# Where the bfloat16 weight copies of an encoder layer are written from, and two projection weights loaded in eight parts

## The diff under test

Every copy is now written from an on-chip buffer. A table (AT) says for each chunk and block in which pass its copy is written. Copies of layer 0 are stored from WGU and WD when these hold them: eight chunks in pass 0, thirteen and all of WD in pass 1, one in pass 3. Copies of layer 1 are in part stored from WGU and WD in pass 4 (eight chunks, one block); the rest (fourteen chunks and nine block parts, in passes 1, 3 and 5) are cast into XS, the float32 buffer for input rows, viewed as bfloat16, and stored from there by SyncE's queue a little later. A pass whose copy is there loads bfloat16. WIN and WOUT are loaded in eight parts each, spread over pass 0 and pass 1, and the tables, the pooling constants and the last gain move.

```diff
+AT = {
+    "gu0": (1, 1, 1, 1, 0, 0, 0, 1, 0, 0, 0, 1, 0, 1, 1, 1, 0, 1, 1, 3, 1, 1),
+    "gu1": (3, 4, 4, 1, 3, 3, 3, 3, 3, 3, 5, 3, 4, 3, 3, 4, 4, 3, 3, 4, 4, 4),
+    "wd0": (1, 1, 1, 1),
+    "wd1": (1, 3, 5, 4),
+    "win": (55.59, 7.41),
+    "wout": (1.54, 3.97),
+    "lag": 1.9,
+    "tables": 84.93,
+    "pool": 93.97,
+    "gfin": 26.95,
+    "through": (3.8, 10.79),
+    "start0": 3.91,
+}
+GU_WRITTEN = [AT["gu0"], AT["gu1"]]
+WD_WRITTEN = [AT["wd0"], AT["wd1"]]
 def gu_cast_load(s, c):
-    return s in (0, 1, 2) or (s == 3 and c >= 11) or (s == 4 and c >= 6)
+    layer = PASSES[s][0]
+    p = GU_WRITTEN[layer][c]
+    return s <= p if PASSES[p][0] == layer else s < p
 def wd_cast_load(s, b):
-    return s in (0, 1, 2) or (s == 3 and b >= 2) or (s == 4 and b >= 1)
+    layer = PASSES[s][0]
+    p = WD_WRITTEN[layer][b]
+    return s <= p if PASSES[p][0] == layer else s < p
 def gu_keep(s, c):
-    return (s == 1 and c < 11) or (s == 3 and c >= 11)
+    return GU_WRITTEN[PASSES[s][0]][c] == s
 def wd_keep(s, b):
-    return (s == 1 and b < 2) or (s == 3 and b >= 2)
-RECAST = {3: [("gu", c) for c in range(6)] + [("wd", 0)],
-          5: [("gu", c) for c in range(6, NCH)] + [("wd", b) for b in range(1, 4)]}
+    return WD_WRITTEN[PASSES[s][0]][b] == s
+def passed_through(s):
+    if PASSES[s][0] == 1:
+        return []
+    return ([("gu", c, 0) for c in range(NCH) if GU_WRITTEN[1][c] == s]
+            + [("wd", b, part) for b in range(4) if WD_WRITTEN[1][b] == s for part in range(3)])
+THROUGH = [(s,) + item for s in range(NPASS) for item in passed_through(s)]
...
         if s == 0:
-            places += [(8.2, ("load_wd", 0, 0)), (12.2, ("load_wd", 0, 1)), (16.2, ("load_wd", 0, 2)), (60.2, ("load_const", 0)), (84.2, ("load_const", 3)), (96.2, ("load_const", 1))]
+            places += [(8.2, ("load_wd", 0, 0)), (12.2, ("load_wd", 0, 1)), (16.2, ("load_wd", 0, 2)), (AT["tables"], ("load_const", 3)), (AT["pool"], ("load_const", 1))]
+            places += [(AT["win"][0] + AT["win"][1] * i, ("load_win", i)) for i in range(8)]
         if s == 1:
-            places += [(0.6, ("load_const", 2)), (30.2, ("load_const", 4))]
+            places += [(AT["gfin"], ("load_const", 4))] + [(AT["wout"][0] + AT["wout"][1] * i, ("load_wout", i)) for i in range(8)]
+        through = [j for j, item in enumerate(THROUGH) if item[0] == s]
+        for i, j in enumerate(through):
+            x = AT["through"][0] + (len(fills) - AT["through"][1]) * i / len(through)
+            places += [(x, ("through_in", j)), (x + AT["lag"], ("through_out", j))]
...
                         if t == 0:
-                            e.wait_ge(win_in, 16)
+                            e.wait_ge(win_in, 128)
...
-                elif kind == "recast":
-                    _, (what, k), ps, c = s
-                    e.wait_ge(*full(*last_up(gu_number(ps, c))))
-                    if what == "gu":
-                        e.dma_start(out=wgu_b[1][k], in_=wgu_d[1][k]).then_inc(recast, 16)
-                    else:
-                        rs = slice(BLOCKS[k][0] * 128, (BLOCKS[k][-1] + 1) * 128)
-                        e.dma_start(out=wd_b[1][rs, :], in_=wd_d[1][rs, :]).then_inc(recast, 16)
+                elif kind == "load_win":
+                    k = s[1]
+                    e.dma_start(out=WIN[:, k, :], in_=win_d[k * 128:(k + 1) * 128, :]).then_inc(win_in, 16)
+                elif kind == "through_in":
+                    j = s[1]
+                    if j >= 2:
+                        e.wait_ge(*through_written(j - 2))
+                    if j < 2 or THROUGH[j - 2][0] != THROUGH[j][0]:
+                        for t in last_xs(THROUGH[j][0]):
+                            e.wait_ge(normed, nth("xn", t, 0))
+                    to, of, _ = through_side(j)
+                    e.dma_start(out=to, in_=of).then_inc(through_in[j % 2], 16)
...
+                elif kind == "through_out":
+                    j = s[1]
+                    e.wait_ge(through_in[j % 2], 16 * (j // 2 + 1))
+                    of, _, to = through_side(j)
+                    e.dma_start(out=to, in_=of).then_inc(through_out[j % 2], 16)
```

More of the change, by code:

```diff
@@ L187, in order @@
                 for kept_s, kept_c in [divmod(s * NCH + u[2] + 2, NCH)]:
-                    if gu_keep(kept_s, kept_c):
+                    if kept_s < NPASS and gu_keep(kept_s, kept_c):
                         places.append((x + 0.2, ("keep_gu", kept_s * NCH + kept_c)))
@@ L201, in order @@
         if s == 0:
-            places += [(8.2, ("load_wd", 0, 0)), (12.2, ("load_wd", 0, 1)), (16.2, ("load_wd", 0, 2)), (60.2, ("load_const", 0)), (84.2, ("load_const", 3)), (96.2, ("load_const", 1))]
+            places += [(8.2, ("load_wd", 0, 0)), (12.2, ("load_wd", 0, 1)), (16.2, ("load_wd", 0, 2)), (AT["tables"], ("load_const", 3)), (AT["pool"], ("load_const", 1))]
+            places += [(AT["win"][0] + AT["win"][1] * i, ("load_win", i)) for i in range(8)]
         if s == 1:
-            places += [(0.6, ("load_const", 2)), (30.2, ("load_const", 4))]
-        for k, what in enumerate(RECAST.get(s, [])):
-            c = k * 20 // len(RECAST[s])
-            places.append((fills.index(("up", s, c, 0)) + 0.2 + 0.01 * k, ("recast", what, s, c)))
+            places += [(AT["gfin"], ("load_const", 4))] + [(AT["wout"][0] + AT["wout"][1] * i, ("load_wout", i)) for i in range(8)]
[3 more added lines that the diff above has]
+            places += [(x, ("through_in", j)), (x + AT["lag"], ("through_out", j))]
         p = hosted(s)
@@ L219, in order @@
                 room.append(room[-1] + w)
-            first = room[0] if 1 <= p <= 6 else room[4] + 0.1
+            first = room[0] if 1 <= p <= 6 else room[int(AT["start0"])] + 0.1
             for x, st in steps:
@@ L370, in build_program @@
         wd_cast, wd_in, wd_kept = sem("wd_cast"), sem("wd_in"), sem("wd_kept")
-        recast = sem("recast")
+        through_in = [sem(f"through{i}_in") for i in range(2)]
+        through_out = [sem(f"through{i}_out") for i in range(2)]
         mask_in, gain_in, table_in = sem("mask_in"), sem("gain_in"), sem("table_in")
@@ L420, in wd_stored, with through_written, through_side, last_through @@
             return wd_kept, 16 * len([m for m in range(n + 1) if wd_keep(*divmod(m, 4))])
+        def through_written(j):
+            return through_out[j % 2], 16 * (j // 2 + 1)
+        def through_side(j):
+            _, what, k, part = THROUGH[j]
+            to = XS[:].bitcast(BF16)[:, j % 2, :]
+            if what == "gu":
+                return to, wgu_d[1][k], wgu_b[1][k]
+            chunks = BLOCKS[k][2 * part:2 * part + 2]
+            rs = slice(chunks[0] * 128, (chunks[-1] + 1) * 128)
+            return (to.rearrange("p (c n) -> p c n", c=2)[:, 0:len(chunks), :],
+                    wd_d[1][rs, :].rearrange("(c p) n -> p c n", p=128),
+                    wd_b[1][rs, :].rearrange("(c p) n -> p c n", p=128))
+        def last_through(before):
+            return [max(j for j in range(len(THROUGH)) if j % 2 == side and THROUGH[j][0] < before)
+                    for side in range(2) if any(j % 2 == side and THROUGH[j][0] < before for j in range(len(THROUGH)))]
+        def last_xs(before):
+            return [t for t in xs_tiles if first_pass_of(t) <= before][-2:]
+        def first_copy_use(ps, written):
+            return not any(PASSES[q][0] == PASSES[ps][0] for q in range(written + 1, ps))
+        def gu_written(layer, c):
+            p = GU_WRITTEN[layer][c]
+            if PASSES[p][0] == layer:
+                return gu_stored(gu_number(p, c))
+            return through_written(THROUGH.index((p, "gu", c, 0)))
+        def wd_written(layer, b):
+            p = WD_WRITTEN[layer][b]
+            if PASSES[p][0] == layer:
+                return [wd_stored(p * 4 + b)]
+            return [through_written(THROUGH.index((p, "wd", b, part))) for part in range(3)]
         def last_up(n):
@@ L607, in tensor_program @@
                         if t == 0:
-                            e.wait_ge(wout_in, 16)
+                            e.wait_ge(wout_in, 128)
                         e.wait_ge(*free("attn", t))
@@ L838, in pool_program @@
                 elif kind == "load_const":
-                    if s[1] == 0:
-                        e.dma_start(out=WIN[:], in_=win_d.rearrange("(k p) n -> p k n", p=128)).then_inc(win_in, 16)
-                    elif s[1] == 1:
+                    if s[1] == 1:
                         e.dma_start(out=BPOOL[:], in_=bpool_d).then_inc(pool_in, 16)
@@ L844, in pool_program @@
                         e.dma_start(out=MASK[:], in_=mask_d).then_inc(mask_in, 16)
-                    elif s[1] == 2:
-                        e.dma_start(out=WOUT[:], in_=wout_d.rearrange("(k p) n -> p k n", p=128)).then_inc(wout_in, 16)
-                elif kind == "recast":
-                    _, (what, k), ps, c = s
-                    e.wait_ge(*full(*last_up(gu_number(ps, c))))
```

(30 more changed lines are left out.)

## The program it belongs to

```
h = h + 0.5 * swiglu(rms_norm(h, ffn1_norm), w_gate1, w_up1, w_down1)   # 1024 -> 2816 -> 1024
u = rms_norm(h, mix_norm) @ w_in                                        # 1024 -> 1280: q | k | v | pool
a = window_attention(q, k, v, sink)                                     # +-128 tokens, 8 heads, 2 kv heads
p = multiscale_pool(pool channels)
h = h + concat([a, p]) @ w_out                                          # 1024 -> 1024
h = h + 0.5 * swiglu(rms_norm(h, ffn2_norm), w_gate2, w_up2, w_down2)
out = rms_norm(h, final_norm)
```

## The kernel as it stood

| what | value |
|---|---|
| times, three runs | 2480.62, 2621.29 (median), 2816.48 us |
| profiled execution, its slowest core's span | 2471.8 us (eight cores: 2442.4 to 2471.8 us) |
| TensorE (PE) busy | 2309.7 us, 93% |
| VectorE, ScalarE, GpSimd busy | 1383.2, 801.0, 261.8 us |
| casting queue (software_dynamic) | 138.82 MB, 29.5% of 16 DMA engines' span |
| other loads and stores (hardware_dynamic) | 224.70 MB, 28.0% |
| casting loads of WGU, bfloat16 loads of wgu1b, of wgu2b | 93, 121, 138 |

### Its profile

The page is one execution under the profiler, slowest core; times in us unless marked ns, Lnnn a source line. Parts: engine busy times, 40 slices in busy tenths (PEclk is TensorE's granted clock), DMA queues, the critical chain, the costliest instruction groups (busy, mean ns, idle before and its releaser), DMA issues.

```text
span 2471.8 us, 39414 instructions; the slowest of 8 cores (2442.4 to 2471.8 us)
## 1 busy us (share of the span) xinstructions
PE 2309.7 (93%) x12708; PEld 1124.9 (46%) x12708; DVE 1383.2 (56%) x2385; ACT 801.0 (32%) x1538; POOL 261.8 (11%) x519
## 2 busy tenths in 40 slices
PE   6997999999999897999999999999999989999997
PEld 4553444444444443444444444444444445544443
DVE  3454664466544575456754476645764466657644
ACT  2212441234421343223432144312442234434311
POOL 2211111211111200001000010001000010000101
PEclk9998999999999999999999999999999999999998
DMA  8899656876988879555235442354424452333353
GB/s 157 155 180 210 116 99 127 153 223 145 176 199 171 195 163 149 182 166 177 93 106 178 144 171 97 109 170 152 164 90 141 158 198 88 112 102 108 113 174 111
DMA packets 122100, 366.04 MB, mean 148 GB/s; under 512 B 11632, under 2 KB 12144, under 8 KB 121328
## 3 DMA queue, kind: packets, MB, share of 16 engines
q0 software_dynamic: 41440, 138.82, 29.5%
q1 hardware_dynamic: 80464, 224.70, 28.0%
HBM read 425.22 MB, written 51.38 MB: 193 GB/s over the span
## 4 chain that ended last, share of the span: by engine, by line
PE 76%; DMA 10%; DVE 5%; issue 4%; ACT 3%; POOL 1%; DVEq 0%; ACTq 0%; SPq 0%; POOLq 0%
PE ps L492 38%; PE ps L504 24%; PE ps L527 5%; PE ps L613 4%; DMA WD<-wd 3%; DMA WGU<-wgu1b 3%; DMA WGU<-wgu 2%; PE ps L561 1%; DVE P L789 1%; PE ps L515 1%; DVE XNTB L739 1%; DMA wd1b<-WD 1%; PE ps L549 1%; ACT P L675 1%; PE ps L573 1%
## 5 line engine op out<-in xcount | busy, mean ns | idle before, releaser
L492 PE MATMUL ps<-XNT,WGU 128*128 128x512 bf16 (+2 forms) x5984 | 1286.9, 370 | 29.2 <-DMA WGU<-wgu1b 16.3
L492 PEld LDWEIGHTS ps<-XNT,WGU 128*128 128x128 bf16 x5984 | 577.0, 98 | 638.7 <-issue 65.1
L504 PE MATMUL ps<-WD,HID 128*128 128x512 bf16 x2816 | 642.4, 382 | 6.2 <-DMA WD<-wd 5.1
L630 ACT ACTIVATE TH<-ps 128x512 f32<-128x512 f32 (+1 forms) x374 | 213.3, 570 | 1067.3 <-PE ps L492 1067.3
L725 DVE SCALAR_TENSOR_TENSOR H<-ps,H 128x512 f32<-128x512 f32 x512 | 350.3, 690 | 237.0 <-PE ps L504 236.4
L708 DVE SCALAR_TENSOR_TENSOR SG<-TH,ps 128x512 bf16<-128x512 f32 (+1 forms) x374 | 244.4, 654 | 421.4 <-ACT TH L630 420.5
L504 PEld LDWEIGHTS ps<-WD,HID 128*128 128x128 bf16 x2816 | 270.9, 98 | 330.5 <-issue 26.5
L713 DVE TENSOR_TENSOR HID<-ps,SG 128x512 bf16<-128x512 f32 (+1 forms) x374 | 247.0, 660 | 178.1 <-PE ps L492 156.5
L675 ACT ACTIVATE P<-SC,NM 128x385 bf16<-128x385 f32 (+1 forms) x256 | 154.1, 605 | 201.8 <-DVE NM L779 201.2
L858 POOL TENSOR_SCALAR SS<-SS 128x1 f32<-128x1 f32 x128 | 36.3, 284 | 1470.9 <-ACT JUNK L637 1465.4
L527 PE MATMUL ps<-WIN,XNTB 128*128 128x288 bf16 (+2 forms) x768 | 153.7, 348 | 26.6 <-DVE XNTB L739 26.6
(11 more groups left out here) (59 smaller groups left out, 1019.3 us busy)
## 6 DMA issues: line engine op xcount, KB each, us to landing
WGU<-wgu2b SPq DMA_DIRECT2D x138, 512.0 KB, 3.6
WGU<-wgu1b SPq DMA_DIRECT2D x121, 512.0 KB, 4.0
WGU<-wgu POOLq DMA_DIRECT2D x93, 512.0 KB, 9.6
WD<-wd2b SPq DMA_DIRECT2D x63, 512.0 KB, 4.5
WD<-wd1b SPq DMA_DIRECT2D x56, 512.0 KB, 4.8
WD<-wd POOLq DMA_DIRECT2D x41, 512.0 KB, 9.7
out<-H POOLq DMA_DIRECT2D x32, 512.0 KB, 5.3
H<-x POOLq DMA_DIRECT2D x27, 512.0 KB, 7.9
```

The costliest lines, as they stand in the source:

```text
L492: i = e.matmul(out=PS[bank(*s)][:, 0:nn], lhsT=w[:, 0 if kind == "gate" else 1, k, :], rhs=XNT[ps % 2][:, k, o:o + nn], start=(k == 0), st ...
L504: i = e.matmul(out=PS[bank(*s)][:], lhsT=HID[:, hid_slot(ps, c), li * 128:(li + 1) * 128], rhs=WD[:, ci, nh * 512:(nh + 1) * 512], start=( ...
L630: e.activation(out=TH[:, k % 2, 0:nn], in_=PS[bank(*s)][:, 0:nn], func=AF.Tanh, scale=0.5).then_inc(tanh_done, 1)
```

## A guess before measuring

The prediction took TensorE to bound the kernel: 32 us won back less 8 us paid in pass 0 is 24 us net, from the lowest time of 2480.6 us, stated as 2455 us, range 2405 to 2640 us.

## Timing with the edit

New time over old: 0.9855, so faster.

| what | before | after |
|---|---|---|
| median of the times | 2550.95 us (4 runs) | 2525.57 us (4 runs) |
| lowest time | 2477.83 us | 2441.20 us |
| ratio after to before, 95% interval | | 0.9855 [0.9831, 0.9878] |
| span of the profiled execution, slowest core | 2471.8 us | 2439.7 us |
| TensorE busy, share of the span | 93% | 94% |

The change makes the kernel 1.45% faster, clear of its interval, and 36.6 us in the lowest times. The medians stand higher because in some executions of either kernel cores of one die ran at a lower granted clock; the ratio leaves these out, and the last row of the second table of passes leaves out two such cores.

What follows compares the result with a forecast made beforehand.

Steps and rivals of the forecast that it cites:

- only idle time and clock in the first 950 us can be won: Whole kernel: only TensorE's idle or lower-clocked time is winnable; all transfer-caused idle time lies in the first 950 us.
- 8 us are paid in pass 0 for its eight stores: Pass 0: eight added stores of 512 KB, 23 us of transfers where DMA engines are full, cost 8 us.
- the longest wait for the normalized rows, 13.3 us: Handover from pass 0 to pass 1: a 17.01 us store of a copy leads to this wait, which can come back.
- 32 us come back, of waits for weights, that wait and some clock: Gain term: 32 of 53.5 us return, from 34.2 us weight waits, 13.3 us XN wait and some 6 us clock.
- the two large loads of the projection weights are behind the long wait at the start of pass 1: Handover to pass 1: projection and output weights come as one large transfer each; splitting them lets other transfers get in between.
- the passages through XS could cost as much as the old copies: Strongest opposing case: pass 0 stores and XS passages hold up loads, costing 60 us against 30 won: 2510 us.
- 2455 us: Whole kernel: the predicted time, from 24 us net gain off the lowest time of 2480.6 us.
- Within 2%: Whole kernel: outcome of a time within 2% of before, chance 0.66; faster by over 2% 0.22, slower 0.12.

## Review

### Why the prediction was right in part and wrong in part

The main cause: in the kernel before, TensorE stood still in two passes for work that casting transfers of GpSimd's queue held up: 12.0 us in pass 1 for a normalization, which stood in that queue behind a casting load that itself waited 19.91 us until its buffer's copy was stored, and 16.3 us in pass 5 for bfloat16 loads beside the casts. The change takes many of these casts out of the two passes, and that wins more than is paid in the passes that make the copies now. All pass lengths here are means over the eight cores.

Pass 5 goes from 194.4 to 178.9 us because most copies of the second network are no longer made there. With these copies put back as casts within device memory, pass 5 took 199.9 us (on six cores) and the kernel 2469.63 us at its lowest, beside 2470.31 of the kernel before.

Pass 1 goes from 199.5 to 182.8 us because eight of its chunks are stored in pass 0, so that pass 1 loads them in bfloat16 through SyncE's queue and casts 14 chunks in place of 22. With these eight put back it took 208.3 us and the kernel 2456.89 us in place of 2441. It is not that fewer copies are stored in pass 1: it stores thirteen chunks and four blocks now, and stored eleven and two before; and of two kernels that cast all 22 chunks there, the one that stored 21 of them took 208.3 us for the pass and the one that stored eleven 207.9. Whether the number of casts counts or their places in the pass was not separated.

Pass 0 pays 9.1 us and pass 3 pays 4.3. Passes 2 and 4, which cast fewer chunks of the second network, gain 5.3 and 3.2 us. By passes, then, the copies of the second network bring 15.5 + 5.3 + 3.2 - 4.3 = 19.7 us, and those of the first 16.7 - 9.1 = 7.6. Neither move is worth anything alone: with only the copies of the second network moved (and the loads in parts) the ratio was 0.9988, since pass 3 then took 203.0 us and pass 1 207.9; with only those of the first moved it was 1.0059 [1.0006, 1.0111]; with both it is 0.9855.

- That only idle time and clock in the first 950 us can be won: nearly right. All that follows pass 6 changed by 0.3 us of 1355.5. But pass 5 ran to 1000 us on the slowest core, and the longer of the two waits that went there, 10.4 us, ended at 988 us; a cast for a copy was still issued at 969 us.
- That 8 us are paid in pass 0 for its eight stores: right, 9.1 us; without these stores pass 0 took 142.8 us. The wait that grew is the first for WD, from 3.3 to 7.3 us on the slowest cores.
- That the longest wait for the normalized rows, 13.3 us, hangs on a late store of a copy at the start of pass 1, and can come back: misread. That wait lies in the first 30 us of the kernel and stayed (13.6 us). The wait behind the store was another, of 12.0 us, and that one went.
- That 32 us come back, of waits for weights, that wait and some clock: this term was too small. Passes 1, 2, 4, 5 and 6 gave 16.7 + 5.3 + 3.2 + 15.5 + 0.9 = 41.6 us. Of its parts the waits for weights gave less than was hoped, from 34.2 to 27.1 us on the slowest cores, as new ones arose in passes 0 and 3, and the waits for normalized rows 15.8 us. The clock had been counted in one stretch of 62 us alone, at 6 us; counted in the same way over passes 1 and 5 of the slowest cores (granted clock from 0.95 to 0.98 and from 0.95 to 1.00, busy 180.94 and 174.04 us), it comes to 5.4 + 8.7 us, an estimate.
- That pass 3 would pay 4.3 us was not in the sum. It now passes twelve chunks and a block through XS. With six chunks and a block passed through there it took 179.4 us, as long as before (179.5). So the larger number passed there is what costs. With the same copies made as casts within device memory pass 3 took 182.0 us, so 1.8 of the 4.3 us are the way through XS, whose stores stand among the bfloat16 loads in SyncE's queue.
- That the two large loads of the projection weights are behind the long wait at the start of pass 1: wrong. This is the step that failed as a cause. With the loads in eight parts and nothing else changed the kernel took 0.9987 of the time before, pass 1 stayed at 199.2 us, and GpSimd still stood up to 21.3 us at one store. The chain of waits had named that store rightly; the store was taken for a victim of the large loads. It had left SyncE's queue late, behind a store that waited for a casting load of WD of 24.45 us; with the large loads in parts that casting load still took 17.34 us and the store behind it 20.39. In the changed kernel the parts are worth some 8.6 us (2441.20 and 2441.37 us, against 2449.89 with whole loads). With whole loads TensorE waited 5.9 us in pass 1 for a bfloat16 load that it did not wait for with parts: that load is issued behind a store from XS, and the store waits for a cast which took 29.68 us beside the whole load and 25.9 beside the parts.
- That the passages through XS could cost as much as the old copies: where they are placed now they cost hardly more than casts within device memory, with which the kernel took 2439.50 us. All 16 chunks and three blocks sent through XS in pass 5 do cost: 211.4 us for the pass.
- The number: 2455 us was counted from the lowest time, 24 us under 2480.6, and the measured step by the lowest times is 36.6 us. It was then stated as the time itself, and there it failed: the median after is 2525.57 us, and 2455 lies 3.8% under the 2550.95 us of before, while the ratio moved by 1.45%. That the range of 2405 to 2640 us held the median is owed to its width. "Within 2%" was the likeliest outcome and came, though more than half of the gain came from the copies of the second network, while the argument was about the start of pass 1.

The Trainium skill, page "DMA: Bandwidth & Descriptors", section "Issuing engines are not separate DMA queues", says that transfers started by the sync and the gpsimd engine end on the same 16 DMA engines and interleave. The trace agrees: in the kernel before, loads that SyncE issued (those of wgu1b) landed in 4.0 us in the median over the span, and in up to 43.0 us beside GpSimd's casts in pass 5. The same page of the Trainium skill, section "Rules for kernel authors", advises one transfer of 1 MiB and more for bandwidth. By it the eight parts of 320 KB and 256 KB would have lost something; the runs show no loss alone (0.9987) and a gain of some 8.6 us in the changed kernel, where a bfloat16 load stood behind a cast that took 29.68 us beside the whole load and 25.9 beside the parts.

What stays open, besides what is said above: whether in pass 5 the casts slow the bfloat16 loads by sharing the DMA engines alone or also at the device memory was not separated.

### What to carry to other kernels

A queue that issues transfers in order and also holds small compute instructions can pass a wait for a store on to them (here 19.91 us of GpSimd at one store became 12.0 us of TensorE): look for where a queue stands still and what stands behind it, not for how full the DMA engines are (pass 1 became shorter while its DMA share rose from 0.75 to 0.96). Work that can be done in any of several passes is to be spread so that no pass has both its own casts and the copies of others; here, moving one set into a pass that kept the other gained nothing (ratio 0.9988). Before a cause is read from the longest piece of a chain, ask what the piece itself had waited for, and try that part alone.

### What the runs showed of the hardware that was not expected

A 512 KB load of bfloat16 weights, 4.0 us in the median of the whole span of the kernel before, took up to 43.0 us there beside casting transfers within device memory, in a pass whose mean DMA share was 0.83.

In such passes one core of a neighbouring pair is slower. With the copies of layer 1 put back as casts within device memory in their old passes, pass 5 took 192.1, 192.9 and 191.9 us on cores 0, 2 and 6 and 208.3, 206.1 and 208.1 us on their neighbours 1, 3 and 7. In the kernel before it was 189.0, 190.7, 192.0 and 192.2 us on cores 0, 2, 5 and 6 and 195.0, 198.5, 197.5 and 200.2 on cores 1, 3, 4 and 7. In the changed kernel all eight lie between 177.7 and 179.7 us. The order can turn: in the kernel before with the large loads in parts, cores 0, 2, 5 and 6 were the slower ones, at 196.7, 196.0, 190.0 and 190.9 us against 191.4, 190.9, 183.0 and 188.4 on 1, 3, 4 and 7. No run here tells what sets it.
